# Two-layer decoder on eight cores: the first loads reordered in quarters, and the stabiliser's recursion as one scan

### Which function is being tuned?

```python
D_MODEL = 2048; BATCH = 8; SEQ = 2048; NH_A = 8; DK_A = 128; DV_A = 256; CHUNK = 64
...
def _mlstm_chunkwise(q, k, v, ig, lf):
...
        bcum = jnp.cumsum(fc, axis=-1)                # inclusive log-forget cumsum in chunk
        gtot = bcum[..., -1]
...
        wlog = gtot[..., None] - bcum + ic
        m_new = jnp.maximum(gtot + m_st, jnp.max(wlog, axis=-1))
        wk = jnp.exp(wlog - m_new[..., None])
        decay = jnp.exp(gtot + m_st - m_new)
...
def _mlstm_layer(x, w_in, gate_b, conv_w, conv_b, head_g, w_out, ln_g, ln_b):
    u = jnp.einsum("bsd,de->bse", x, w_in)
    qk, v, o, z, gates = jnp.split(u, [2 * QK_A, 2 * QK_A + V_A, 2 * QK_A + 2 * V_A, 2 * QK_A + 3 * V_A], axis=-1)
    qk = jax.nn.silu(_causal_depthwise_conv(qk, conv_w, conv_b))
...
    ig, fg = jnp.split(gates, 2, axis=-1)
...
    lf_h = jax.nn.log_sigmoid(fg).transpose(0, 2, 1)
    h = _mlstm_chunkwise(qh, kh, vh, ig_h, lf_h)
...
    h = jax.nn.sigmoid(o) * h * jax.nn.silu(z)
    y = jnp.einsum("bse,ed->bsd", h, w_out)
    return _layernorm(ALPHA * x + y, ln_g, ln_b)
...
def reference(x, ...):
    # layer 0: _mlstm_layer; then one shared K/V from its output; layer 1: _stick_breaking_layer
```

### What does the change do?

The x blocks are loaded differently: blocks 0 and 1 in quarters of 4 chunks, blocks 2 and 3 in halves as before; each load waits for the third load ahead of it in one list, and the q and k weights of both heads come before block 1. The 16 chains run in another order: all four on block 0, then on block 1 three chains side by side, in steps of 4 chunks, then the fourth, then blocks 2 and 3. The stabiliser's recursion becomes one `tensor_tensor_scan` over 8 segments of 17 columns on one partition, with a first column of -1e30 that starts each segment anew, and a few operations that arrange its operands and results. `chain4` moves ahead of the second gate product, and the last silu moves from before the first gate product to behind the first value product.

```diff
--- before.py
+++ after.py
@@ -209,8 +209,8 @@
 
         XTv = mv(0, 4 * KC * 512).rearrange("p (b c j) -> p b c j", b=4, c=KC)
         for tb in range(4):
-            for hf in range(2):
-                kb.reg(("XT", tb, hf), tb * 16 * K + 8 * K * hf, 8 * K, "xt")
+            for q in range(4):
+                kb.reg(("XT", tb, q), tb * 16 * K + 4 * K * q, 4 * K, "xt")
         for t in range(NT):
             kb.reg(("X1T", t), (t // 4) * 16 * K, 16 * K, "x1t")
 
@@ -260,7 +260,10 @@
         TMP = al(128, F32, "TMP")
         SMX = al(2, F32, "SMX")
         ROW = al(512, F32, "ROW")[0:1, :].rearrange("p (a b) -> p a b", a=4)
-        MROW = al(136, F32, "MROW")[0:1, :]
+        SCN = al(3 * 136, F32, "SCN")[0:1, :]
+        SD0, SD1, SR2 = (SCN[:, 136 * i:136 * (i + 1)] for i in range(3))
+        hv = lambda ap: ap.rearrange("p (h t) -> p h t", h=8)
+        th = lambda ap: ap.rearrange("p (t h) -> p h t", h=8)
 
         def rsqrt(v, y, rk, wk):
             kb.op("pool", lambda: G.tensor_tensor(out=y, in0=v, in1=NH, op=ALU.pow), R=rk + ["NH"], W=[wk])
@@ -418,6 +421,8 @@
         sel(MASKC, ALU.is_ge, "MASKC")
         kb.op("dve", lambda: V.tensor_copy(out=IDB, in_=ID32), R=["ID32"], W=["IDB"])
         kb.op("dve", lambda: V.memset(Z3, 0.0), W=["Z3"])
+        kb.op("dve", lambda: V.memset(SCN, 0.0), W=["SCN"])
+        kb.op("dve", lambda: V.memset(hv(SD0)[:, :, 0:1], -1e30), R=["SCN"], W=["SCN"])
         kb.op("dve", lambda: V.memset(NH, -0.5), W=["NH"])
         for i in range(4):
             kb.op("dve", lambda: V.memset(VX[i][:, 256:257], 1.0), W=[("VX", i)])
@@ -434,9 +439,9 @@
             for w in range(2):
                 ld_qk1(h, w)
 
-        def ld_x(tb, hf, after=()):
-            kb.dma("pool", f"xt{tb}{hf}", XTv[:, tb, 8 * hf:8 * hf + 8, :], xT_in[tb][:, 8 * hf:8 * hf + 8, :],
-                   W=[("XT", tb, hf)], A=list(after))
+        def ld_x(tb, q, n, after=()):
+            kb.dma("pool", f"xt{tb}{q}", XTv[:, tb, 4 * q:4 * (q + n), :], xT_in[tb][:, 4 * q:4 * (q + n), :],
+                   W=[("XT", tb, q + x) for x in range(n)], A=list(after))
 
         def ld_g(h, after=()):
             kb.dma("pool", f"wag{h % 2}", WAG[h % 2], a_g[h], W=[("WAG", h % 2)], A=list(after))
@@ -448,26 +453,21 @@
             ld_g(h)
             ld_v(h)
 
-        ld_x(0, 0)
-        ld_qk1(0, 0)
-        ld_x(0, 1, [("XT", 0, 0)])
-        ld_qk1(0, 1, [("WQK", 0)])
-        kb.dma("pool", "wgi", WGI, a_gi, W=["WGI"], A=[("XT", 0, 1)])
-        ld_x(1, 0)
-        ld_x(1, 1, [("WQK", 1)])
-        ld_qk1(1, 0, [("XT", 1, 0)])
-        ld_qk1(1, 1, [("XT", 1, 1)])
-        ld_x(2, 0, [("WQK", 2)])
-        ld_x(2, 1, [("WQK", 3)])
-        ld_x(3, 0, [("XT", 2, 0)])
-        ld_x(3, 1, [("XT", 2, 1)])
-        ld_g(0, [("XT", 3, 0)])
-        ld_v(0, [("XT", 3, 1)])
+        first = [(lambda a: ld_qk1(0, 0, a), ("WQK", 0))]
+        first += [(lambda a, q=q: ld_x(0, q, 1, a), ("XT", 0, q)) for q in range(4)]
+        first += [(lambda a: ld_qk1(0, 1, a), ("WQK", 1)),
+                  (lambda a: kb.dma("pool", "wgi", WGI, a_gi, W=["WGI"], A=list(a)), "WGI"),
+                  (lambda a: ld_qk1(1, 0, a), ("WQK", 2)), (lambda a: ld_qk1(1, 1, a), ("WQK", 3))]
+        first += [(lambda a, q=q: ld_x(1, q, 1, a), ("XT", 1, q)) for q in range(4)]
+        first += [(lambda a, tb=tb, q=q: ld_x(tb, q, 2, a), ("XT", tb, q)) for tb in (2, 3) for q in (0, 2)]
+        first += [(lambda a: ld_g(0, a), ("WAG", 0)), (lambda a: ld_v(0, a), ("WAV", 0))]
+        for x, (fn, key) in enumerate(first):
+            fn([first[x - 3][1]] if x >= 3 else [])
 
         qkbanks = [[3, 1, 2]]
         qkn = [0]
 
-        def qk_block(h, w, tb):
+        def qk_block(h, w, tb, step=8):
             s = (2 * h + w) % 4
             bank = qkbanks[0][qkn[0] % len(qkbanks[0])]
             u = qkn[0] % 2
@@ -475,8 +475,8 @@
             for c in range(KC):
                 kb.op("pe", lambda: P_.matmul(PS[bank][:, :], lhsT=WQK[s][:, c, :], rhs=XTv[:, tb, c, :],
                                               start=(c == 0), stop=(c == KC - 1)),
-                      R=[("WQK", s), ("XT", tb, c // 8)], W=[("ps", bank)], inc=(c == KC - 1))
-                if c == 7:
+                      R=[("WQK", s), ("XT", tb, c // 4)], W=[("ps", bank)], inc=(c == KC - 1))
+                if c % step == step - 1 and c != KC - 1:
                     yield None
             hl = (2 * h + w) % 4
             ch = 8 * w + h
@@ -508,9 +508,9 @@
                 kb.op("act", lambda: A_.activation(out=dst[:, b, :], in_=ACC[u], func=AF.Silu),
                       R=[("ACC", u)], W=[(dk, b)])
 
-        def qk_full(h, w, tb):
+        def qk_full(h, w, tb, gen=None):
             flush = list(silu_pend)
-            for _ in qk_block(h, w, tb):
+            for _ in gen or qk_block(h, w, tb):
                 pass
             if flush:
                 u, dst, dk, b = silu_pend.pop(0)
@@ -523,21 +523,25 @@
                     kb.op("pe", lambda: P_.matmul(PS[5][:, t * 16:(t + 1) * 16],
                                                   lhsT=XTv[:, tb, c, (t % 4) * 128:(t % 4 + 1) * 128],
                                                   rhs=WGI[:, c, :], start=(c == 0), stop=(c == KC - 1)),
-                          R=[("XT", tb, c // 8), "WGI"], W=[("ps", 5)], inc=(c == KC - 1 and t % 4 == 3))
-
-        qk_full(0, 0, 0)
-        qk_full(0, 1, 0)
+                          R=[("XT", tb, c // 4), "WGI"], W=[("ps", 5)], inc=(c == KC - 1 and t % 4 == 3))
+
+        for h in range(2):
+            qk_full(h, 0, 0)
+            qk_full(h, 1, 0)
         gif(0)
-        qk_full(0, 0, 1)
-        qk_full(0, 1, 1)
+        abreast = [(0, 0), (0, 1), (1, 0)]
+        gens = [qk_block(h, w, 1, 4) for h, w in abreast]
+        for _ in range(3):
+            for g in gens:
+                next(g)
+        for (h, w), g in zip(abreast, gens):
+            qk_full(h, w, 1, g)
+        qk_full(1, 1, 1)
         gif(1)
-        for tb in range(2):
-            qk_full(1, 0, tb)
-            qk_full(1, 1, tb)
-        gif(2)
         for h in range(2):
             qk_full(h, 0, 2)
             qk_full(h, 1, 2)
+        gif(2)
         gif(3)
         g3 = PS[5][:, 0:256].rearrange("p (t g) -> p t g", g=16)
         gi3 = GI.rearrange("p (t h) -> p t h", h=8)
@@ -565,20 +569,18 @@
         qk_full(1, 0, 3)
         kb.op("pe", lambda: P_.matmul(PS[0][0:1, 0:128], lhsT=SMX[:, 0:1], rhs=ID32, start=True, stop=True),
               R=["SMX", "ID32"], W=[("ps", 0)])
-        kb.op("dve", lambda: V.tensor_copy(out=ROW[:, 0:2, :], in_=PS[0][0:1, 0:256].rearrange("p (a b) -> p a b", a=2)),
-              R=[("ps", 0)], W=["ROW"])
-        kb.op("dve", lambda: V.memset(MROW, 0.0), W=["MROW"])
-        for t in range(NT):
-            sl = slice(t * 8, (t + 1) * 8)
-            sl1 = slice((t + 1) * 8, (t + 2) * 8)
-            kb.op("dve", lambda: V.tensor_tensor(out=ROW[:, 2, sl], in0=MROW[:, sl], in1=ROW[:, 0, sl], op=ALU.max),
-                  R=["MROW", "ROW"], W=["ROW"])
-            kb.op("dve", lambda: V.tensor_tensor(out=MROW[:, sl1], in0=ROW[:, 2, sl], in1=ROW[:, 1, sl],
-                                                 op=ALU.subtract), R=["ROW"], W=["MROW"])
-        kb.op("dve", lambda: V.tensor_tensor(out=ROW[:, 3, :], in0=MROW[:, 0:128], in1=ROW[:, 2, :], op=ALU.subtract),
-              R=["MROW", "ROW"], W=["ROW"])
+        kb.op("dve", lambda: V.tensor_copy(out=hv(SD1)[:, :, 1:17], in_=th(PS[0][0:1, 0:128])),
+              R=[("ps", 0)], W=["SCN"])
+        kb.op("dve", lambda: V.tensor_scalar(out=hv(SD0)[:, :, 2:17], in0=th(PS[0][0:1, 128:256])[:, :, 0:15],
+                                             scalar1=-1.0, scalar2=None, op0=ALU.mult), R=[("ps", 0), "SCN"], W=["SCN"])
+        kb.op("dve", lambda: V.tensor_tensor_scan(out=SR2, data0=SD0, data1=SD1, initial=0.0, op0=ALU.add, op1=ALU.max),
+              R=["SCN"], W=["SCN"])
+        kb.op("dve", lambda: V.tensor_copy(out=th(ROW[:, 2, :]), in_=hv(SR2)[:, :, 1:17]), R=["SCN"], W=["ROW"])
+        kb.op("dve", lambda: V.tensor_tensor(out=th(ROW[:, 3, :]), in0=hv(SR2)[:, :, 0:16], in1=hv(SD0)[:, :, 1:17],
+                                             op=ALU.add), R=["SCN", "ROW"], W=["ROW"])
+        kb.op("dve", lambda: V.tensor_tensor(out=ROW[:, 3, :], in0=ROW[:, 3, :], in1=ROW[:, 2, :], op=ALU.subtract),
+              R=["ROW"], W=["ROW"])
         qk_full(1, 1, 3)
-        flush_silu()
         ld_head(1)
         ld_qk(2)
         ld_qk(3)
@@ -590,7 +592,7 @@
             for c in range(lo, hi):
                 kb.op("pe", lambda: P_.matmul(PS[1][:, :], lhsT=XTv[:, t // 4, c, (t % 4) * 128:(t % 4 + 1) * 128],
                                               rhs=WAG[h % 2][:, c, :], start=(c == 0), stop=(c == KC - 1)),
-                      R=[("XT", t // 4, c // 8), ("WAG", h % 2)], W=[("ps", 1)], inc=(c == KC - 1))
```

(6 more changed lines are left out.)

### What did one profiled run look like?

How to read it: one execution, slowest core, us unless ns; L and a number is a source line. 1 busy time by engine, 2 the same in 40 slices (tenths; PEclk the granted TensorE clock), 3 DMA queues, 4 the chain that set the end, 5 groups by cost and what they waited for, 6 DMA issues and landing times.

```text
span 2792.0 us, 48371 instructions; the slowest of 8 cores (2776.0 to 2792.0 us)
## 1 busy us (share of the span) xinstructions
PE 2624.0 (94%) x13827; PEld 1281.9 (46%) x13827; DVE 1929.7 (69%) x3345; ACT 1069.5 (38%) x2299; POOL 164.0 (6%) x307
## 2 busy tenths in 40 slices
PE   6899999999999998999999999999999999956997
PEld 2455555555555653444444444444444444423443
DVE  3545555555555446773788898889889888867777
ACT  1344444444444542332333343333333333323111
POOL 1000011000001100000000000000000000000000
PEclk8999999999999999999999999999999999978999
DMA  9702133141204227886556766676677665471553
GB/s 138 136 11 54 25 70 70 41 85 25 55 10 79 50 71 188 223 221 127 89 98 110 114 110 105 112 111 105 105 114 114 108 103 103 81 203 33 161 181 129
DMA packets 416209, 283.56 MB, mean 102 GB/s; under 512 B 356176, under 2 KB 380624, under 8 KB 411344
## 3 DMA queue, kind: packets, MB, share of 16 engines
q1 hardware_dynamic: 395792, 180.26, 30.0%
q0 software_dynamic: 20160, 100.21, 21.2%
HBM read 239.00 MB, written 50.07 MB: 104 GB/s over the span
## 4 chain that ended last, share of the span: by engine, by line
PE 77%; DVE 8%; issue 6%; DMA 4%; ACT 3%; SPq 1%; DVEq 0%; POOL 0%; ACTq 0%; POOLq 0%
PE PS L880 32%; PE PS L323 11%; PE PS L591 11%; PE PS L476 7%; PE PS L608 5%; PE PS L958 4%; PE PS L1030 4%; DVE M L495 3%; DMA M<-M 1%; ACT M L487 1%; SPq L133 1%; DVE M L492 1%; DMA M<-a_qk 1%; DVE M L980 1%; PE PT L691 1%
## 5 line engine op out<-in xcount | busy, mean ns | idle before, releaser
L880 PE MATMUL PS<-M 128*128 128x512 bf16 x4096 | 977.9, 379 | 31.6
L980 DVE TENSOR_TENSOR_SCAN M<-M 128x513 f32<-128x513 f32 (+3 forms) x640 | 698.3, 1097 | 164.3 <-ACT M L961 155.3
L880 PEld LDWEIGHTS PS<-M 128*128 128x128 bf16 x4096 | 380.1, 97 | 542.8 <-issue 155.6
L961 ACT ACTIVATE M<-PS 128x512 f32<-128x512 f32 (+3 forms) x640 | 339.2, 534 | 491.2 <-PE PS L958 364.9
L323 PE MATMUL PS<-M 128*128 128x512 bf16 x2048 | 462.1, 386 | 37.5 <-DVE M L350 16.3
L591 PE MATMUL PS<-M 128*128 128x512 bf16 x2048 | 487.2, 381 | 9.4 <-ACT M L599 9.4
L988 DVE TENSOR_TENSOR M<-M 128x512 bf16<-128x512 f32 (+3 forms) x640 | 365.3, 591 | 0.1
L323 PEld LDWEIGHTS PS<-M 128*128 128x128 bf16 x2048 | 200.2, 99 | 288.9 <-issue 64.1
L591 PEld LDWEIGHTS PS<-M 128*128 128x128 bf16 x2048 | 189.4, 98 | 216.9 <-issue 17.6
L476 PE MATMUL PS<-M 128*128 128x512 bf16 x1024 | 245.5, 387 | 27.6 <-DMA M<-a_qk 16.1
L601 DVE SCALAR_TENSOR_TENSOR M<-M 128x256 f32<-128x256 f32 x128 | 54.4, 425 | 283.6 <-ACT M L599 283.6
(11 more groups left out here) (117 smaller groups left out, 1852.3 us busy)
## 6 DMA issues: line engine op xcount, KB each, us to landing
M<-b_wp POOLq DMA_DIRECT2D x64, 512.0 KB, 5.9
y<-M SPq DMA_DIRECT2D x59, 512.0 KB, 3.6
M<-a_g POOLq DMA_DIRECT2D x8, 2048.0 KB, 17.2
M<-x SPq DMA_DIRECT2D x32, 512.0 KB, 5.1
M<-y SPq DMA_DIRECT2D x22, 512.0 KB, 5.2
M<-M SPq DMA_TRANSPOSE x680, 2.5
M<-xT POOLq DMA_DIRECT2D x8, 1024.0 KB, 12.2
M<-a_qk POOLq DMA_DIRECT2D x16, 512.0 KB, 8.7
```

What stands on the lines that cost most here:

```text
L880: kb.op("pe", lambda: P_.matmul(PS[bank][:, :], lhsT=WR[w][:, c, :], rhs=XTv[:, tb, c, :], start=(c == 0), stop=(c == KC - 1)), R=[("WR", ...
L961: kb.op("act", lambda: A_.activation(out=U[us][:, 512 - w:512], in_=PS[zb][:, 0:w], func=AF.Sigmoid, scale=-scale), R=[("ps", zb)], W=[("U ...
L980: kb.op("dve", lambda: V.tensor_tensor_scan(out=rev(P[ps], 512 - w, 513), data0=rev(U[us], 512 - w, 513), data1=d1, initial=init, op0=ALU. ...
```

### How fast was the old version?

| | |
|---|---|
| median of 3 runs | 2793.69 us (lowest 2791.17) |
| profiled execution, its own time | 2793.3 us; span of the slowest core 2792.0 us |
| busy over the span | PE 94%, DVE 69%, ACT 38%, POOL 6% |
| PE busy and granted clock, 0 to 20 us | 3.57 us, 1.00 |
| 20 to 40, 40 to 60 | 12.56 us at 0.76; 16.24 us at 0.81 |
| 60 to 80, 80 to 100 | 20.00 us at 1.00; 18.03 us at 1.00 |
| 100 to 120, 120 to 140 | 11.63 us at 0.74; 16.42 us at 0.91 |
| 140 to 160 and on | 19.6 to 20.0 us at 1.00 |
| DMA busy share, 20 to 120; 120 to 140 | 0.94 to 1.03; 0.22 |
| first value product (L608) | starts at 104.13, takes 1.91 us |
| one gate group (L523) | 1.76 us |

### What did the forecast say?

The prediction took loading (up to about 80 us) and then the stabiliser to bound the first 130 us: 14.4 us from the stabiliser plus 1 to 2 from loads, about 16, from 2793.7 to 2778 us, range 2770 to 2786.

### What happened to the run time?

Faster: a run takes 0.84% less time than it did.

The changed kernel took 2769.0 and 2772.0 us (median 2770.5) against 2792.1 us before: the ratio is 0.9916, 95% interval 0.9891 to 0.9941, so 16 to 30 us less; by the medians it is 21.6. The profiled execution took 2772.0 us. In it all cores end sooner than before, and closer together: at 2762.1 to 2770.7 us, mean 2766.2, where the profiled execution before has 2776.0 to 2792.0 us, mean 2784.0.

What follows compares the result with a forecast made beforehand.

Steps and rivals of the forecast that it cites:

- main term: Stabiliser's stage: third gate product starts 13 us sooner, its first half takes about 1.9 instead of 3.32 us; 14.4 us together.
- the order of waits: Stabiliser's chain holds VectorE from 100.36 to 109.4 us; convolution, silu and gate eviction behind it keep TensorE waiting 8.37 us.
- The scan's price: Stabiliser: 513 columns take about 1.1 us, 136 well under 0.5; with five small operations the chain takes about 2 us.
- the new order moves the same bytes, so block 2 is complete at about 65 again: Loading up to about 80 us: second half of x block 2 arrives about when it did, at 65.36 us before.
- the loads' term: Start of the kernel: four chains done sooner bring only about 2 us, counted as 1 to 2 us in the sum.
- this part of the sum: Behind block 2: half a chain, three chains, two gate groups; 65.4 + 1.8 + 10.4 + 3.5 = 81.1 us.
- the strongest way to the other side: Loading: quarter loads land blocks 2 and 3 some 20 us later, kernel ends at about 2798 us; no separate chance given.
- The price of a low clock: Behind the wait for block 2: a start at the lower clock may take 1 to 2 us of the loads' gain.
- What the start saves should reach the end whole: Behind the first 130 us TensorE is nearly full to the end, so none of the saving is lost.

### Why was the prediction right in its main term and too small?

The main cause of the gain is the stabiliser's stage. Between the first gate product and the output projection the kernel before took 935.5 us on the mean of the cores and the changed one 920.4; the stabiliser's part of the change alone, on a base with copies in place of late transposes, took 935.6 down to 920.3, and the new loads and order of chains alone left it at 935.9.

The forecast was about 16 us less and 2778 us, in a range from 2770; measured were 2770.5 us, at the very edge of it. Between the two profiled executions, the slowest core of each, the gain of 21.3 us adds up so: 15.1 from the first gate product to the output projection (forecast 14.4), 4.7 ahead of it (forecast 1 to 2), 2.0 given back behind it (forecast none), and 3.5 because the slowest core ended closer to the mean (no term).

1. The prediction put this stage at 14.4 us: 13 by the third gate product, 1.4 by the faster clock behind it. Right: 12.7 and 1.6 on the mean of the cores (the third product's first half took 3.46 us, now 1.89), and 0.8 more up to the output projection. It also had the order of waits right: VectorE's 32 small operations (9 us) held the last convolution, this the silu, this the gate eviction, this TensorE. With the scan alone the third gate product came 9.5 us sooner; moving the weights' broadcast ahead of the second gate product and the silu behind the first value product took away the other 3.2 us and the slow start of the third product. The scan's price was read from a mean over four widths (1.1 us); a scan over 513 columns alone takes 1.27 us. The bound drawn from it, well under 0.5 us for 136 columns, held all the same: 0.43.

2. The step that failed is "the new order moves the same bytes, so block 2 is complete at about 65 again", on which the loads' term of 1 to 2 us was built. Block 2 was complete at 59.3 to 62.0 us, and the term measured 4.7 us at the first gate product on the mean of the cores. The step was wrong in two ways. First, 65.4 was core 7 alone, the slowest; the kernel before had 58.9 to 66.0 over its cores, 61.9 on the mean, so that on the mean the arrival moved by only 1.7 us. Nor was it what TensorE had waited for: on every core of the kernel before, the last wait for x was for block 1 and ended between 38.4 and 44.1 us; only the changed kernel waits for block 2, until 59.9 us on the mean. From there to the end of the gate groups it took 17.1 us, where the forecast had 15.7 and 1 to 2 for a low clock: this part of the sum held, from an earlier start.

Second, the arrival does not depend on the bytes alone. With the old loads, sizes and order, but each load waiting only for the third one ahead, block 2 was complete at 59.7 us on the mean, where the base needed 64.0, and core 2's loading between 40 and 60 us went from 143 and 149 to 169 and 172 GB/s. The old waits had kept the queue short of work. The Trainium skill ("DMA: Bandwidth & Descriptors", "Anatomy of one DMA — SWDGE (gpsimd) path") gives each such transfer a fixed part of about 2 us beside its bytes, most of it for completion; the trace agrees in direction, since a queue with more transfers outstanding moved more, but no run here measured that part by itself. By themselves these earlier arrivals were worth 1.8 us at the first gate product (99.9 to 98.0); the new order of the chains, with quarters and weights first, brought it to 94.3. What the forecast named as the strongest way to the other side, quarter loads that land blocks 2 and 3 some 20 us later, did not come.

3. The price of a low clock behind the wait for block 2, put at 1 to 2 us, was right: the chains there took 13.93 us for 56 matmuls (one record is missing) on the slowest core, where 64 take 13.97 at the full clock, so about 1.7 us were lost. Not foreseen was that block 3's first chain took 5.05 us instead of 3.61, behind two gate groups in a row. It cost nothing, since before the next step waited 1.31 us there for the exponentials: from the start of this chain to that step's matmuls it is 4.9 us in both kernels.

4. "What the start saves should reach the end whole" failed too, by less. The attention layer's projections took 1176.8 and 1176.6 us before and after, so nothing is lost there, but the output projection ahead of them took 235.7 and 237.1. With the late transposes replaced by copies, the new loads and order alone were 5.2 us ahead at the start of this stage and 2.3 at the end on the mean of the cores in the traces (1.1 over all executions), as the stage grew from 230.3 to 233.3 us. Beside the stabiliser's part they took another 3.2 us off the mean of the cores (2763.6 to 2760.4), and nothing off the slowest core (2768.5 and 2769.7 us).

Waits and clock account roughly for this growth. With the new loads and order alone, TensorE's waits in it for loads of the mLSTM output and for VectorE rose from 5.2 to 7.4 us on the mean of the cores, and its granted clock fell from 0.996 to 0.991, which is an estimated 1.2 us of 230. In the real kernel the waits rose from 9.5 to 10.3 us (4.4 to 5.5 of them for loads) and the clock fell from 0.992 to 0.990. Single cores scatter more than that. Waits of the slowest core in this stage, first before, then after (us in total, times, longest):

```profile
PE PS L323 <- DVE M L363: 7.0, 1, 7.0
PE PS L323 <- DMA M<-mid_a: 3.7, 4, 1.4
```

```profile
PE PS L326 <- DMA M<-mid_a: 10.4, 5, 6.8
PE PS L326 <- DVE M L353: 1.8, 1, 1.8
```

Why TensorE waits longer there stays open. That cores which reach this stage closer together hinder each other's transfers would be an explanation, but the runs do not bear it out: in the real kernel the cores reached it 5.4 us apart before and 5.2 after, and with three loads in flight alone they were 3.9 us apart and the stage took 230.7 us, as on the base (5.9 us apart).

5. The time is that of the slowest core. The mean core gained 17.8 us, near the 16 forecast; the slowest gained 21.3, as the cores' ends lay 16.0 us apart before and 8.6 after. The prediction took 16 us off one core's time and had no term for this. How much the change narrows the spread stays open, for it varies from one execution to the next: with copies in place of the transposes it was 14.8 to 19.6 us for the old kernel, 10.9 to 16.0 with the new loads and order alone, 5.0 to 20.4 with the stabiliser's part alone, and 9.1 to 17.4 with the whole change. Without the copies ten other executions of the kernel before had 12.2 to 25.5 us, the two of the changed kernel 8.6 and 6.1. Part of the 3.5 us may be luck of the pair.

### What carries over to other kernels?

A chain of tiny operations on one partition costs its number, not its size: look for what stands behind it in the same engine's order, and put a recursion max(a + x, b) into one scan. Read an arrival on all cores before it bounds a sum, and look whether the engine waited for it at all; the profiled core is the slowest one, and what held it back may be the very thing that a new order of waits takes away. Time saved ahead of a stage that waits for transfers can be given back in it: check with the length of each stage, not with the end alone.

### What did the runs show of the hardware that was not expected?

- The same bytes in the same order came 4.3 us sooner (64.0 to 59.7 us, mean of 8 cores of one trace each) only by letting each load wait for the third ahead of it. Four traces with the old waits have 61.9 to 64.4 us.
- Behind two gate groups in a row, 128 matmuls with 16 moving columns each, TensorE's clock fell although the engine was busy, as stretches of the slowest core after the change show (the clock is the third number from the end). In the three traces with two groups in a row, the next chain of 16 matmuls took 4.97 to 5.30 us on 19 of the 24 cores, and 3.6 on the rest; behind the last group of the five traces with single groups it took 3.6 us on all 40. No run moved a group without the rest of the new order.

```profile
72.00:76.00 4.00, 3.85 (x80) 2.71 (x79) 3.25 (x6) 1.57 (x5) 0.00 (x0) 1.00 0.94 152
76.00:80.00 4.00, 3.90 (x70) 2.47 (x69) 2.34 (x5) 1.59 (x2) 0.00 (x0) 0.70 1.05 180
80.00:84.00 4.00, 4.00 (x19) 1.77 (x18) 0.39 (x1) 1.46 (x4) 0.54 (x1) 0.87 0.95 162
```

- A scan over 136 columns on one partition took 0.43 us, as much as one over 129 columns on 128 partitions; 32 operations of 8 columns went out one every 0.26 us and took 0.15 each. Scans of the attention layer in the kernel before, by width (busy us, mean ns of one):

```profile
L980 DVE TENSOR_TENSOR_SCAN M<-M 128x513 f32<-128x513 f32 x448 | 570.6, 1274 | 99.1 <-ACT M L961 91.5 <-DVE M L988 0.2
L980 DVE TENSOR_TENSOR_SCAN M<-M 128x129 f32<-128x129 f32 x64 | 27.0, 421 | 3.1 <-ACT M L961 3.1
```

  These two give 2.2 ns for each further column, where a plain operation on two operands in the same trace gives 1.0 (154 ns for 8 columns, 279 for 128, on one partition). The Trainium skill ("DVE: opcode table, instruction layouts, handler registers and perf-mode slots", "6. Datapath and trigger behaviour") says that the built-in scan runs at half throughput; the two slopes agree with that.
- With 680 plain copies in place of as many transposes the output projection of the first layer took 230.3 us instead of 235.7 (means of one trace each), and the 1176 us of attention did not change.
